# Samples' delta rule inside the prompt's chains, head norms by rows beside memory attention, and an inversion with fewer products

**Trace summary.** How to read it: one execution, slowest core, us unless ns; L and a number is a source line. 1 busy time by engine, 2 the same in 40 slices (tenths; PEclk the granted TensorE clock), 3 DMA queues, 4 the chain that set the end, 5 groups by cost and what they waited for, 6 DMA issues and landing times.

```text
span 2442.2 us, 35594 instructions
## 1 busy us (share of the span) xinstructions
PE 2124.3 (87%) x13666; PEld 1902.1 (78%) x13666; DVE 1159.1 (47%) x1801; ACT 741.4 (30%) x1281; POOL 526.9 (22%) x600
## 2 busy tenths in 40 slices
PE   4899898975779999997898689999499999999991
PEld 4788797863659999996654387777499999999991
DVE  2345566527232222222233437741377677766673
ACT  1233422203022221211123301101355555555551
POOL 0100101020002302310030023300164345534451
PEclk8999999956689999999998769989699999999996
DMA  7322000030212342324070226540597779877773
GB/s 199 88 64 76 28 1 4 1 98 26 84 37 87 83 117 70 100 66 115 1 269 1 69 96 233 226 127 1 154 295 215 210 233 279 251 213 223 240 216 116
DMA packets 324175, 305.99 MB, mean 125 GB/s; under 512 B 20589, under 2 KB 306688, under 8 KB 319936
## 3 DMA queue, kind: packets, MB, share of 16 engines
q1 hardware_dynamic: 305044, 225.73, 31.7%
q0 software_dynamic: 19024, 78.72, 9.5%
HBM read 276.42 MB, written 28.14 MB: 125 GB/s over the span
## 4 chain that ended last, share of the span: by engine, by line
PE 62%; issue 20%; DVE 6%; POOL 4%; DMA 2%; ACT 1%; POOLq 0%; ACTq 0%; DVEq 0%; SPq 0%
PE bank L1245 14%; PE bank L540 12%; PE bank L1241 7%; PE bank L1155 6%; POOL actL L2382 2%; PE bank L1240 2%; PE bank L782 2%; PE bank L767 1%; PE bank L777 1%; PE bank L1172 1%; POOL actH L2379 1%; PE bank L933 1%; PE bank L937 1%; PE bank L935 1%; PE bank L1074 1%
## 5 line engine op out<-in xcount | busy, mean ns | idle before, releaser
L540 PE MATMUL bank<-hT,w_ring 128*128 128x260 f32 x1600 | 364.4, 390 | 17.2 <-DVE hT L1310 16.0
L540 PEld LDWEIGHTS bank<-hT,w_ring 128*128 128x128 f32 x1600 | 310.0, 194 | 67.7 <-DVE hT L1310 16.8
L1245 PE MATMUL bank<-eh,ex_high 128*128 128x352 f32 x1232 | 352.3, 356 | 0.0
L1241 PE MATMUL bank<-eh,gu_pair_low 128*128 128x176 f32 x1408 | 319.4, 247 | 0.0
L1241 PEld LDWEIGHTS bank<-eh,gu_pair_low 128*128 128x128 f32 x1408 | 265.0, 191 | 0.0
L1859 DVE TENSOR_TENSOR gu_pair_low<-gu_pair,ex_high 128x1024 fp32r<-128x1024 f32 x176 | 218.6, 1247 | 45.6 <-ACT ex_high L2258 45.5
L1245 PEld LDWEIGHTS bank<-eh,ex_high 128*128 128x128 f32 x1232 | 233.0, 189 | 0.0
L1925 ACT ACTIVATE arena<-bank 128x512 f32<-128x512 f32 (+3 forms) x196 | 84.8, 454 | 371.2 <-PE bank L540 202.2
L2258 ACT ACTIVATE ex_high<-gu_pair 128x1024 fp32r<-128x1024 f32 x176 | 179.5, 1050 | 43.7 <-DMA gu_pair<-in_we_gate 20.6
L1245 PE MATMUL bank<-eact,ex_high 128*128 128x352 f32 x640 | 180.3, 355 | 0.0
L1241 PE MATMUL bank<-eact,down_pair_low 128*128 128x176 f32 x704 | 162.7, 246 | 0.0
(11 more groups left out here) (469 smaller groups left out, 3765.9 us busy)
## 6 DMA issues: line engine op xcount, KB each, us to landing
down_pair<-in_we_down SPq DMA_DIRECT2D x32, 1408.0 KB, 13.4
gu_pair<-in_we_gate SPq DMA_DIRECT2D x40, 1024.0 KB, 10.3
gu_pair<-in_we_up SPq DMA_DIRECT2D x40, 1024.0 KB, 7.9
w_ring<-in_w_in_a SPq DMA_DIRECT2D x26, 512.0 KB, 3.8
w_ring<-in_w_gate SPq DMA_DIRECT2D x22, 512.0 KB, 3.9
w_ring<-in_w_up SPq DMA_DIRECT2D x22, 512.0 KB, 3.8
arena<-in_w_down SPq DMA_DIRECT2D x16, 704.0 KB, 5.4
slots<-arena POOLq DMA_DIRECT2D x4, 2560.0 KB, 19.1
```

The source lines that it names most:

```text
L540: mm = pe.matmul(out[i][:, 0:hi - lo], w_ring[:, s, kt, :], rhs[:, kt, lo:hi], start=(kt == 0), stop=(kt == KT - 1))
L1241: mm = pe.matmul(out[:, 0:SLOTS], low, x[:, 0, :], start=False, stop=False)
L1245: mm = pe.matmul(out[:, 0:2 * SLOTS], top, x.rearrange("p a b -> p (a b)"), start=False, stop=last)
```

**Old kernel.**

- time, median of 3 runs: 2440.95 us (2440.87 to 2444.88)
- the profiled execution: 2443.8 us, its span 2442.2 us
- mean granted clock of TensorE: 0.913
- busy in the span: PE 2124.3 us (87%), PEld 1902.1 (78%), DVE 1159.1 (47%), ACT 741.4 (30%), POOL 526.9 (22%)
- moved by DMA: 305.99 MB, 125 GB/s over the span
- chain that ended last: PE 62%, issue 20%, DVE 6%, POOL 4%, DMA 2%

**Reference program.**

```
h = rmsnorm(x); proj = h @ w_in                       # q, k, v (short conv, silu), z, b, a, memory queries
q, k = l2norm(q), l2norm(k); beta = sigmoid(b); g = -exp(a_log) * softplus(a + dt_bias)
S_t = e^g_t S_{t-1} (I - beta_t k_t k_t^T) + beta_t k_t v_t^T;   o_t = S_t^T q_t
o = rmsnorm(o, g_onorm) * silu(z)                     # a norm over the 128 values of each head
o_mem = softmax(mq mk^T / 8) mv
x = x + concat([o, o_mem]) @ w_out; x = x + swiglu(rmsnorm(x))
```

**Modification.** It touches five places; everything else of the kernel stays as it is.

1. Start. SyncE issues the second layer's four key/value blocks ahead of the page table. VectorE converts the table behind its first norm. On TensorE and ScalarE the stream's sum of squares stands between the two layers' memory projections: its per-partition sums (`stream_parts`) ahead of the first layer's transposes, the total (`stream_total`) behind them.
2. Inversion. In levels 0 to 4 Z and its pick are gone: VectorE transposes Dinv into Einv (blocks of 32 x 32). Level 0 has no product: VectorE picks LT's elements into Einv and transposes into Dinv. GpSimd writes the unit matrix into Einv alone.
3. Samples' delta rule. The six states are loaded into ring slots behind the third block of output weights; GpSimd multiplies each by its decays (`egs`, 128x1024) and builds two masked key tensors (128x1024, 64x1024) in two more ring slots, all behind the first group's q products. TensorE reads the states between vn and o of the first group's chunks (2, 2, 1, 1 heads), all reads into one bank. VectorE does the small steps for all heads at once. The outer products stand between o and ds of the second group's chunks, three half heads in each, and VectorE adds each half head with one 128x512 addition. GpSimd stores the states behind these, ahead of the prompt's states.
4. Head norms and memory attention. The six heads' sums of squares go into the rows of one bank each half (`one_of` puts a head's sum into its row), root and reciprocal are taken once of 6x260 for each half, and 12 products with `sel` spread a head's row over the partitions. These steps and those of memory attention 0 are interleaved by a written order on TensorE, VectorE and ScalarE. SyncE loads the samples' memory when the prompt's states are stored, and the last five blocks of output weights behind the samples' stores. The first block of the output projection waits for each head's norm as it reaches it.
5. MLA attention. The scores of head h+1 are issued ahead of the turns of head h, with banks 0 to 3 fixed for scores, 4 to 6 for turns and 7 for the output.

```diff
@@ TensorE: start
                 for blk in range(4):
                     weights_block(pe, ("kv", l, blk), mnT[:, l], [(0, MEM)])
+                if l == 0:
+                    stream_parts(NORM_MIX0, 0)
...
+                if l == 0:
+                    stream_total(NORM_MIX0)
-            stream_norm_sum(NORM_MIX0, 0)
@@ TensorE: delta rule
+            def sample_reads(h):
+                s = loops["state_slots"][h]
+                b = claim(pe, "sk", pinned=7) if h == 0 else bank[7]
+                pe.wait_ge(decayed, h + 1)
+                for n in range(NB):
+                    at = 2 * (h * NB + n)
+                    mm = pe.matmul(b[:, at:at + 2], state_of(h)[:, n * P:(n + 1) * P], qkv[:, h:h + H + 1:H, S + n],
+                                   start=True, stop=True)
...
+            def sample_updates(h, half):
+                b = claim(pe, ("outer", h, half))
+                for j in range(4):
+                    mm = pe.matmul(b[:, j * P:(j + 1) * P], key_mask(h // 4)[rows_at(h), 4 * half + j, :],
+                                   vtok2[rows_at(h), h // 4, :], start=True, stop=True)
...
-                for lv in range(LEVELS):
+                for lv in range(1, LEVELS):
...
+                        if lv < INNER:
+                            continue
                         b = claim(pe, ("Z", h, lv))
...
+                    if grp == 0:
+                        for h in ((0, 1), (2, 3), (4,), (5,))[c]:
+                            sample_reads(h)
@@ TensorE: behind the chains
-            memory_attention(0)
-            pe.wait_ge(on_done, H)
-            freed(pe, ("mo", 0, 1))
-            pe.wait_ge(samp_ready, 1)
-            mixer_out(0)
+            mem_queries(0)
+            mem_scores(0, 0)
+            head_sums()
+            mem_scores(0, 1)
+            for n in range(3):
+                mem_spread(0, n)
+            mem_turn(0, 0)
+            head_spread(0)
+            head_spread(1)
+            mem_scores(0, 2)
...
+            head_spread(5)
+            mem_turn(0, 3)
+            mem_sample_turn(0)
+            mem_out_rows(0, 1)
+            mem_sample_back(0)
+            mem_sample_out(0)
@@ TensorE: MLA attention
+            attention_scores(0)
             for h in range(H):
-                attention_scores(h)
+                if h + 1 < H:
+                    attention_scores(h + 1)
@@ VectorE: inversion
+                        if lv == 0:
+                            link(dve.copy_predicated(out=by_chunk(Einv[:, i, :]), mask=chosen_of(LEVELS), data=by_chunk(LT[:, i, :])))
+                            dve.transpose(Dinv[:, i, :], Einv[:, i, :]).then_inc(inner, 1)
+                            continue
+                        if lv < LEVELS - 1:
+                            key = ("Y", h, lv)
                             b = filled(dve, key)
+                            dve.copy_predicated(out=by_chunk(Dinv[:, i, :]), mask=chosen_of(lv), data=by_chunk(b)).then_inc(free(key), 1)
+                            if lv < INNER:
+                                freed(dve, key)
+                                dve.transpose(Einv[:, i, :], Dinv[:, i, :]).then_inc(inner, 1)
@@ GpSimd: behind the q products
+                if grp == 0:
+                    freed(pool, "bgs")
+                    for h in range(H):
+                        s = loops["state_slots"][h]
+                        st = state_of(h).rearrange("p (n v) -> p n v", n=NB)
+                        pool.wait_ge(w_loaded[s], 16 * (loops["ring_before"][s] + 1))
+                        pool.tensor_tensor(st, st, egs[:, h, :].unsqueeze(2).to_broadcast([P, NB, P]), ALU.mult).then_inc(decayed, 1)
+                    freed(pool, "skt")
+                    pool.wait_ge(qk_prod, 1)
+                    for part, rows in ((0, slice(0, P)), (1, slice(0, 2 * QB))):
+                        s = loops["mask_slots"][part]
+                        pool.wait_ge(w_used[s], loops["ring_before"][s])
+                        pool.tensor_tensor(key_mask(part)[rows], ktok[rows, part, :].unsqueeze(1).to_broadcast([rows.stop, NB, P]),
+                                           mask8[rows].unsqueeze(2).to_broadcast([rows.stop, NB, P]), ALU.mult).then_inc(kmask_ready, 1)
@@ SyncE
+            weights([("kv", 1, i) for i in range(4)])
             for j in range(GP):
                 sp.dma_start(page_rows[j * P // GP:(j + 1) * P // GP, :],
...
-            weights([("kv", 1, i) for i in range(4)])
```

More of the change, by code:

```diff
@@ L379, in build @@
         small_in = sem("small_in")
[L380 to L381 removed]
+        tables_in = sem("tables_in")
         wq_in = sem("wq_in")
@@ L419, in build @@
         pd_out = sem("pd_out")
-        sd_out = [sem(f"sd_out{i}") for i in range(2)]
+        sd_out = sem("sd_out")
+        decayed = sem("decayed")
+        on_root = sem("on_root")
         co_out = [sem(f"co_out{i}") for i in range(2)]
@@ L527, in freed, with weights_block @@
             eng.wait_ge(bank_free[b], n + 1)
-        def weights_block(pe, key, rhs, spans):
+        def weights_block(pe, key, rhs, spans, before=None):
             s = w_turn[0] % WS
@@ L538, in weights_block @@
             for kt in range(KT):
+                if before is not None:
+                    before(kt)
                 for i, (lo, hi) in enumerate(spans):
@@ L800, in _ @@
                     mm.then_inc(full(("wT", h)), 1)
+                if grp == 1:
+                    pe.wait_ge(vs_ready, 1)
+                    b = claim(pe, "vnt")
+                    for h in range(H):
+                        mm = pe.matmul(b[rows_at(h), h // 4 * P:(h // 4 + 1) * P], vs[:, h, :], ident, start=True, stop=True)
+                    mm.then_inc(full("vnt"), 1)
+                lanes[0] = 7 if grp == 0 else 8
                 for c in range(NT):
@@ new lines, in mem_turn, with mem_out_rows @@
+            def mem_turn(l, m):
+                Pm = mem_bufs[l][0]
+                pe.wait_ge(ms_norm, 8 * l + 2 * (m + 1))
+                for kt in range(2):
+                    b = claim(pe, ("mpt", l, m, kt))
+                    for t in range(NT):
+                        mm = pe.transpose(b[:, t * P:(t + 1) * P], Pm[m % 2][t][:, kt * P:(kt + 1) * P], ident)
+                    mm.then_inc(full(("mpt", l, m, kt)), 1)
+            def mem_out_rows(l, j):
+                PTm = mem_bufs[l][1]
+                b = claim(pe, ("mo", l, j))
+                for i in range(2):
+                    mh = 2 * j + i
+                    for kt in range(2):
+                        freed(pe, ("mpt", l, mh, kt))
+                        mm = pe.matmul(b[i * MD:(i + 1) * MD, :], memv[:, l, kt, mh * MD:(mh + 1) * MD],
+                                       PTm[:, mh % 2, kt, :], start=(kt == 0), stop=(kt == 1))
+                mm.then_inc(full(("mo", l, j)), 1)
```

591 lines of the change are left out of this document (352 added, 239 removed).

**After the run.** New time over old: 0.9516, so faster.

| | before | after |
|---|---|---|
| time, median | 2442.91 us (4 runs, 2440.87 to 2446.12) | 2326.13 us (4 runs, 2324.85 to 2328.13) |
| profiled execution | 2443.8 us, span 2442.2 | 2327.25 us, span 2325.4 |
| mean granted clock | 0.913 | 0.924 |
| busy | PE 2124.3 us, DVE 1159.1, ACT 741.4, POOL 526.9 | PE 2079.8, DVE 1134.4, ACT 729.8, POOL 529.7 |

The ratio of after to before is 0.9516, 95% interval 0.9504 to 0.9529: faster by 4.8%, and 4 us beside the forecast of 2322. The spans differ by 116.8 us. The table splits these by the first TensorE instruction of each stage in the two traces. Positive is time gained; "forecast" is the prediction's terms, sorted to the stages.

A forecast was written before the change was run, and what follows sets the result against it. Limits differed by stage: TensorE in delta rule and MLA attention, no engine throughout behind the chains. Gains 26 + 25 - 13 - 24 + 93 + 11.5 = 118.5 took 2443.8 to 2325.3 us profiled, 2322 median; range 2292 to 2352.

The forecast's parts named there:

- The start: Before the input projection: VectorE no longer waits early for the page table, first block at 61.9 us; 26 us gained.
- The inversion: Delta rule of both head groups: levels 1 to 4 at 5.7 us, level 0 without TensorE; 25 us gained, bounds 20 to 27.
- GpSimd beside VectorE: First group: GpSimd's decays and key masks block five VectorE instructions whose operands lie in SBUF; 13 us lost.
- rival (a): First group: each blocked VectorE instruction waits for one GpSimd instruction, costing 7 us instead of 13; result 2316; chance 0.10.
- The reads: First group's chains: 96 passes reading samples' states add 10.5 us at full clock, plus 1.5 for key transposes ahead.
- Behind the chains: Chains' end to output projection: 157.3 us becomes 64, VectorE's 37.8 plus hand-overs and tail; 93 us gained, bounds 52 to 79.
- rival (c): TensorE stays at the lower clock until the output projection (79 us) and GpSimd runs dry first (20); 2344 us; chance 0.17.
- MLA attention: Next head's scores fill TensorE's wait for probabilities; TensorE itself is late next, 11.4 us a head; 11.5 us gained.
- part 2: Inversion in both head groups: 25 us gained, 11.8 in the first group and 13.3 in the second.
- part 5: Chains' end to output projection: 64 us expected; lower bound 52 with values at full clock and no hand-overs.
- (d): Start: the stream's sums or the weights' queue hold the first block at 88 us, losing the 26; 2348 us; chance 0.08.
- (e): Both groups' delta rule: gaps in every level hold TensorE at 1.2 GHz; slower, about 2459 us; chance 0.04.

**Why the prediction was right, and where a term was off.**

The sum was right (118.5 forecast, 116.8 measured), and so were most steps, but that the sum came so close is luck in part. By the table, the first group's gates and inversion came out 6.8 us better than forecast and its chains 6.5 us worse; the stretch behind the chains came out 3.7 us worse, and code outside the change 4.6 us better.

1. The start was right to 0.2 us, with two misses of some 2.5 us that cancel. The part on SyncE's queue was not needed.
2. The inversion: levels of 5.60 us (forecast 5.7); second group 13.7 (13.3).
3. GpSimd beside VectorE was mis-sized: 13 forecast, 3.6 measured, below the lower bound of 7 that was the price of rival (a). I took five blocked instructions at 1.4 to 4 us each; 13 leaned on a row in which a 128x4 copy lasted 2.17 us. There were four, and each waited only for what was left of one GpSimd instruction, 0.9 us, because the instructions without conflict between them let the two engines fall into step. The reading of the row left out that GpSimd ran two copies and the product there one behind another; VectorE's copy got through only behind the third (rows below, of the kernel before). In the changed kernel, which has half of those copies, the same VectorE copy took 0.95 us at 384.84. The rule of the Trainium skill ("SBUF — State Buffer", Who interferes with whom), that a VectorE instruction with two SBUF inputs contends with a GpSimd instruction that reads SBUF, held: 1.58 to 1.64 us here, against 0.70 for picks that read PSUM. Why VectorE got in behind the first decay, but not behind the first of those copies, no run here shows.

```profile
395.99 0.61 POOL L2351 COPY arena<-CF 128x512 f32<-128x512 f32 x1
396.55 0.60 POOL L2352 COPY arena<-CF 128x512 f32<-128x512 f32 x1
```

4. The reads were mis-sized the other way: 10.5 us of passes were right (23.29 us in smaller runs), but 5 us more came from the clock, 0.82 in those chains and 1.4 ahead of them (which three profiles with the same code there do not have). The forecast counted all of this at full clock since the stretch was at 0.99 before. The gates took 19.1 us instead of 15.5, but they stand ahead of the reads, and the same code took 15.4 to 15.6 in three of the experiments: this is no price of the reads, and may be none of the change. The second group was right: its chains took 10.6 us more, as forecast.
5. Behind the chains: 68.2 against 64, inside the bounds, but by another mechanism. VectorE's work there is the 37.7 us that I took to set the length, with 6 of hand-overs. But TensorE was busy 58.7 of the 65 us from 475 to 540, and 20.00 of 20 from 495 to 515 at clock 0.59. So in the main its passes at the lower clock set the pace, which is what rival (c) supposed. That the stretch fell to 61.1 us where unused products raised the clock agrees. In other profiles with the same code there it took 65.0.
6. MLA attention 10.8 against 11.5; what was "late next" was a copy in ScalarE's queue and one head at the lower clock, not TensorE's work, which is 9.5 us a head.

Three sums do not come out of their terms, and none of them moves the forecast: 13.3 in part 2 should be 13.0 to 13.2, the lower bound of 52 in part 5 should be 50 to 51, and the bounds of all parts add up to about 2291 at the fast end, not 2284.

Of the rivals (a) was nearest in its cause, and the result lies between forecast and (c); (d) and (e) did not come. (e) had a grain: the clock did fall between stages, but recovered in each inversion.

What stays open: at which mixture of waits and narrow passes the clock falls. The same gates took 22.4 to 27.4 us from first product to level 1 in profiles of kernels that agree up to there, and this alone moves the time by some us.

**What to carry to other kernels.**

Price an instruction at the clock of the place it goes to, and then ask whether it changes that clock: a long run of narrow passes slowed what came directly behind, and short runs between wide ones cost only their passes there, but the lower clock came at the end of the chains. Before you credit a change with a few us of a stage, see what that stage takes in other profiles with the same code. When the next stage takes over, look first at the queue of each engine for an instruction that is early without need; here a start without the wait for the page table and for the norm brought 26 us and one copy moved 12.6, beside 19 for the products taken out of levels 1 to 4. VectorE and GpSimd collided one instruction at a time: count the colliding instructions, and take for each what is left of one instruction of the other engine (0.9 us beside decays of 1.9 to 2.3), with a run of them as the upper bound (2.0 us in the row where VectorE waited through three).

**What was not expected of the hardware.**

- The kernel with work that nobody uses was faster: 2317.3 against 2326.1 us, with the granted clock at 0.92 instead of 0.71 in the first 20 us behind the chains. The two intervals just touch, and some 4 of the 9 us are clear of what the stages vary by.
- A run of 32 passes of two columns was followed by products at 0.64 instead of 0.39 us. Runs of 24 passes of 128 columns were not. Runs of 8 passes of two columns with wide products between them were not either within the chains, but the gates behind them were slower in all four such kernels.
- The same instructions of the first group's gates took 15.4 to 22.3 us in kernels that agree up to there.
- GpSimd's products of 128x1024 are slowed by the collision as well: 2.34 us where a pick came in between, 1.90 where none did.
